# A third early projection tile, the sample rows' keys and values as one fp32 unit, and the first adaLN weights ahead of the constants

## The chip, the cores and the metric

One Trainium2 chip; the kernel runs one program on 8 cores, each with its own rows. A core has TensorE (PE, and its weight loads PEld), VectorE (DVE), ScalarE (ACT), GpSimd (POOL) and SyncE (SP), which work through their own instruction lists and meet at semaphores. The metric is the device time of the slowest core, in microseconds.

## The reference, cut to what matters

One transformer layer for 1024 prompt rows and 64 sample rows that share weights:

```
shift, scale, gate = split(silu(c) @ w_ada + b_ada)      # per sequence: one c for the prompt, one for the sample
h = x * (1 + scale) + shift
[qa|ka|va|ga|qb|kb|vb|gb|qi|ki|wi] = h @ w_in
oa = sliding-window attention(qa, ka, va)                # head group A
ob = attention(qb, kb, vb) over the 256 keys that an indexer (qi, ki, wi) scores highest    # head group B
y = [oa * silu(ga) | ob * silu(gb)] @ w_out
x = LayerNorm(ALPHA * x + gate * y)
```

Each core owns 128 prompt rows and 8 sample rows as queries, and computes the keys and values of all 1024 + 64 rows by itself. The indexer's keys decide which keys are taken, so the first projection is made more exact than a plain rounded product: it runs as three products of rounded halves (high x high, high x low, low x high).

## The kernel before, in words

**Input phase, 8 blocks.** The 2048 input features are 8 blocks `p` of two slices of 128 (`NP`, `PK`). For block `p`, SP loads four adaLN chunks of 1 MB (`ada`), one chunk of first-projection weights (`first`, 1.1 MB) and the transposed input of all rows (`in_x_t`, 1.1 MB, two buffers `xs`). Chunks go through a ring of 6 buffers (`RING`): SP issues a chunk when the one six before it has been used (L404 to L417), so its list is strictly in order. TensorE multiplies `c` by the adaLN chunks (`mod_step`, L1005; four 32-column strips of the array at once), DVE and TensorE turn the result into per-feature shift and scale (`mod_rows`, `mod_turn`, `mod_columns`), ACT applies them to the input (`modulate`, L478), DVE splits the modulated input into a high and a low half (`split_h`, L728 and L730, both for one slice), ACT and POOL do so with the weights (`hi_of` L469, `lo_of` L389), and POOL copies the 136 query rows aside (`keep_rows`, L649).

**Units.** Block `p` then is 14 units (`UNITS`): nine of 320 columns (one for each of 8 prompt tiles, one for the 64 sample rows), two of 260 (indexer queries), three of 256 (window keys and values of two prompt tiles and the sample rows). A unit is six matmuls into one of 4 PSUM banks (L1032 to L1034: three products for each of two slices); DVE adds it to the sum in SBUF (`keep`, L743) and so frees the bank. Ahead of them stands one small fp32 unit with the core's 8 sample queries (`own_sample_unit`, L1049), which reads POOL's copy. DVE's list for block `p` is: the small unit's sum, then keep 0, 1, ...; the modulation of block `p+1` is computed between the units of block `p` (`ROW_UNIT`, `TURN_UNIT`), and the two slices of its input are split after keep 7 and keep 10 (`SPLIT_UNITS`), so DVE sits in those splits while TensorE's banks fill.

**Between blocks 6 and 7** TensorE multiplies 14 of the 16 feature slices of the first two of 32 projection tiles (`EARLY_T`, `project`, L1126); the last two slices follow after block 7. In block 7, transposes of the indexer's keys and queries ("sides", `AFTER_UNIT`) stand after units 8, 10, 12 and 13, in PSUM banks 6 and 7 in turn. A side's bank is free when ACT has copied it out and, for keys, DVE has copied it a second time into the upper 64 partitions (`high_keys`, L751). TensorE waits for that before it writes the bank again:

```
if before >= 0:
    pe.wait_ge(side_read, before + 1)
    if SIDE_LIST[before] in KEY_SIDES:
        pe.wait_ge(keys_high, KEY_SIDES.index(SIDE_LIST[before]) + 1)
```

**Tile phase.** The other tiles follow; the indexer's logits are interleaved with tiles 2 and 3 (`SIDE`), ACT and DVE turn them into scores, and DVE runs 32 rounds of a top-k over 1024 keys (L903, L905), with steps of the window attention between given rounds (`TOPK_BETWEEN`). TensorE does its part of such a step after given tiles (`STEP_AT`), and DVE waits for it there. Then come the sample's top-k, head group B's attention (from the first L1203 on), the output projection (L1160) and the layer norm.

SP's list at the start: `c_t` and three constants for the bias lines (L400 to L402), then the chunks. After the second projection tile's chunk it issues four loads of constants (L444, `more_loaded`), for which the first side, POOL and DVE wait.

## Time and profile before

| | us |
|---|---|
| median of 2 runs (480.99 to 482.47) | 481.73 |
| the profiled execution's own time | 481.8 |
| its span on the slowest core, core 3 (cores: 477.8 to 480.0) | 480.0 |
| PE busy / DVE busy / ACT busy / POOL busy | 433.0 / 288.4 / 142.0 / 102.0 |

The span is the time from the first to the last instruction of a core; 1.8 us of the execution's time lie around it. Matmuls are pipelined, so a busy PE is not PE at its peak, and an fp32 matmul stands in the trace as two records. The "chain of waits" is the chain of work that ended last, followed back from the last instruction to what released it. Lines such as L1126 are lines of the kernel before.

### The profile page before, as it was taken

How to read it: one execution, taken by the hardware profiler on the slowest of the kernel's cores; microseconds unless marked ns; L12 is line 12 of the kernel's file. 1: busy time of each engine (PE TensorE's matmuls, PEld its weight loads, DVE VectorE, ACT ScalarE, POOL GpSimd, SP SyncE). 2: the span in 40 equal slices, each digit the busy share in tenths (PEclk: the TensorE clock that was granted, in tenths of full speed). 3: DMA queues.
4: the chain of work that ended last, by engine and by line, in shares of the span. 5: the costliest groups of instructions: out<-in, count | busy, mean ns of one | idle time of the engine just before them, and what ended most of it. 6: DMA issues, size and time to landing. Idle time of an engine off the chain costs nothing.

```text
span 480.0 us, 10071 instructions; the slowest of 8 cores (477.8 to 480.0 us)
## 1 busy us (share of the span) xinstructions
PE 433.0 (90%) x4241; PEld 360.9 (75%) x4241; DVE 288.4 (60%) x563; ACT 142.0 (30%) x278; POOL 102.0 (21%) x95
## 2 busy tenths in 40 slices
PE   5439798898997999999999999999999999999990
PEld 1228687786877799669999899998555548999990
DVE  3153654736558355589999998799685541212226
ACT  1042240422404130542212532210856544100114
POOL 0012350522506310040011131100233121002711
PEclk9759899998999999999999999999999999999996
DMA  7999999999999993685999999977799877099503
GB/s 198 325 341 330 337 331 330 344 334 334 343 335 341 337 336 136 193 242 188 271 300 298 313 260 272 252 246 262 197 284 311 313 266 260 16 330 334 201 0 93
DMA packets 25180, 128.78 MB, mean 268 GB/s; under 512 B 2992, under 2 KB 10112, under 8 KB 10672
## 3 DMA queue, kind: packets, MB, share of 16 engines
q1 hardware_dynamic: 19088, 121.87, 75.7%
q10 hardware_dynamic: 6048, 6.28, 7.4%
q8 instruction: 33, 0.54, 0.4%
q14 instruction: 11, 0.09, 0.1%
HBM read 126.48 MB, written 1.66 MB: 267 GB/s over the span
## 4 chain that ended last, share of the span: by engine, by line
PE 63%; DMA 19%; DVE 10%; issue 3%; ACT 3%; SPq 1%; POOL 1%; DVEq 0%
PE psum L1126 21%; DMA rows_plain<-in_x_t 19%; PE psum L1160 12%; PE psum L1230 4%; PE psum L1005 4%; PE psum L1032 3%; PE psum L1168 3%; PE psum L1256 3%; PE psum L1033 2%; PE psum L1034 2%; DVE rows_plain L905 2%; DVE kept L903 2%; PE psum L1203 2%; PE psum L1101 2%; DVE rows_rounded L728 2%
## 5 line engine op out<-in xcount | busy, mean ns | idle before, releaser
L1126 PEld LDWEIGHTS psum<-kept 128*128 128x128 f32 x1024 | 120.6, 190 | 8.7 <-issue 7.7
L1126 PE MATMUL psum<-kept 128*128 128x136 f32 x1024 | 125.0, 281 | 0.0
L1032 PE MATMUL psum<-weights_rounded,rows_rounded 128*128 128x320 f32 (+3 forms) x224 | 73.8, 330 | 16.6 <-DVE kept L743 10.7
L743 DVE TENSOR_TENSOR kept<-kept,psum 128x320 f32<-128x320 f32 (+3 forms) x98 | 43.4, 459 | 50.0 <-PE psum L1034 49.9
L1033 PE MATMUL psum<-weights_rounded,rows_rounded 128*128 128x320 f32 (+3 forms) x224 | 68.6, 306 | 0.0
L1034 PE MATMUL psum<-weights_rounded,rows_rounded 128*128 128x320 f32 (+3 forms) x224 | 68.4, 305 | 0.0
L1032 PEld LDWEIGHTS psum<-weights_rounded,rows_rounded 128*128 128x128 f32 (+1 forms) x224 | 41.6, 186 | 26.6 <-issue 10.9
L1160 PE MATMUL psum<-scoring_plain,kept 128*128 128x136 f32 x512 | 60.5, 279 | 0.0
L1160 PEld LDWEIGHTS psum<-scoring_plain,kept 128*128 128x128 f32 x512 | 59.7, 190 | 0.3 <-issue 0.3
L675 POOL TENSOR_SCALAR weights_plain<-weights_plain,kept 128x256 f32<-128x256 f32 (+3 forms) x34 | 26.5, 786 | 146.2 <-DVE kept L871 76.6
L389 POOL TENSOR_TENSOR weights_rounded<-kept,weights_rounded 128x1096 fp32r<-128x1096 f32 x14 | 35.7, 2575 | 93.0 <-ACT weights_rounded L469 93.0
L903 DVE MAX8 kept<-rows_plain 128x8 f32<-128x1024 f32 (+1 forms) x50 | 52.8, 1057 | 1.2
L905 DVE MATCH_REPLACE8 rows_plain<-kept,rows_plain 128x1024 f32<-128x1024 f32 (+1 forms) x50 | 52.0, 1041 | 0.0
L469 ACT ACTIVATE weights_rounded<-kept 128x1096 fp32r<-128x1096 f32 x16 | 17.0, 1111 | 89.6 <-DMA kept<-in_w_first 89.6
L1033 PEld LDWEIGHTS psum<-weights_rounded,rows_rounded 128*128 128x128 f32 (+1 forms) x224 | 41.8, 187 | 0.2
L1005 PE MATMUL psum<-kept 128*2 128x128 f32 x1024 | 37.4, 290 | 5.0 <-DMA kept<-in_w_ada_first 3.9
L1034 PEld LDWEIGHTS psum<-weights_rounded,rows_rounded 128*128 128x128 f32 (+1 forms) x224 | 41.7, 186 | 0.2
L478 ACT ACTIVATE rows_plain<-rows_plain,kept 128x896 f32<-128x896 f32 (+2 forms) x48 | 28.9, 681 | 35.8 <-DMA rows_plain<-in_x_t 29.2
L1005 PEld LDWEIGHTS psum<-kept 128*2 128x2 f32 x1024 | 24.7, 88 | 14.6 <-issue 7.2
L564 ACT ACTIVATE weights_plain<-psum 128x512 f32<-128x512 f32 x42 | 23.3, 595 | 41.3 <-PE psum L1230 37.7
L553 ACT ACTIVATE weights_plain<-weights_plain,kept 128x257 f32<-128x257 f32 (+3 forms) x34 | 27.4, 812 | 14.6 <-DVE kept L845 10.3
L943 DVE SCALAR_TENSOR_TENSOR rows_plain<-psum,kept,scoring_plain 128x8 f32<-128x8 f32 (+1 forms) x32 | 7.7, 283 | 36.3 <-PE psum L1160 36.3
(176 smaller groups left out, 429.2 us busy)
## 6 DMA issues: line engine op xcount, KB each, us to landing
kept<-in_w_tiles SPq DMA_DIRECT2D x48, 1024.0 KB, 9.6
kept<-in_w_ada_first SPq DMA_DIRECT2D x32, 1024.0 KB, 16.5
kept<-in_w_ada_gate SPq DMA_DIRECT2D x16, 1024.0 KB, 8.0
rows_plain<-in_x_t SPq DMA_DIRECT2D x8, 1096.0 KB, 23.5
kept<-in_w_first SPq DMA_DIRECT2D x8, 1096.0 KB, 20.4
weights_plain<-bias_lines ACTq DMA_DIRECT2D x16, 256.0 KB, 9.6
scoring_plain<-in_x_rows ACTq DMA_DIRECT2D x1, 1088.0 KB, 10.6
kept<-in_consts SPq DMA_DIRECT2D x1, 992.5 KB, 10.8
```

What stands on the lines that cost most here:

```text
L389: engine.tensor_tensor(w_lo[v % SS], raw, w_hi[v % SS].bitcast(F32), ALU.subtract).then_inc(lo_ready, 1)
L478: ins = act.activation(x[:, i, a:b], x[:, i, a:b], ACT.Identity, bias=m[:, i, w:w + 1], scale=m[:, PK + i, w:w + 1])
L553: ins = act.activation(v, v, ACT.Exp, scale=-1.0, bias=stat[:, i, w:w + 1], accum_out=stat[:, i, 2 + w:3 + w])
L743: dve.tensor_tensor(dst, dst, src, ALU.add).then_inc(kv_read, 1)
L903: dve.max(top, sc).then_inc(step, 1)
L905: dve.match_replace(sc, top, sc, TAKEN).then_inc(step, 1)
L1005: ins = pe.matmul(bank(6 + p % 2)[32 * j:32 * j + 2, 0:P], c_t[:, 2 * k:2 * k + 2], w[:, P * j:P * j + P], start=(k == 0), stop=(k == KT - ...
L1032: pe.matmul(Z, hi, w_hi[f][:, c:c + n], start=(i == 0), stop=False)
L1033: pe.matmul(Z, hi, w_lo[f][:, c:c + n], start=False, stop=False)
L1034: ins = pe.matmul(Z, lo, w_hi[f][:, c:c + n], start=False, stop=(i == PK - 1))
L1126: ins = pe.matmul(tile_psum(t)[:, 0:ROWS], w[:, P * k:P * k + P], h_rows[:, k, :], start=(k == 0), stop=(k == KT - 1))
L1160: ins = pe.matmul(out_psum(t)[:, 0:ROWS], w[:, P * k:P * k + P], mixed[:, k, :], start=(k == 0), stop=(k == KT - 1))
```

## The change

- `c_t` and the three line constants are issued by ACT instead of SP, so SP's first load is the first adaLN chunk; TensorE builds the bias lines before it waits for silu(c).
- The sample rows leave the three-product units. Their 576 columns become one fp32 unit per block (`sample_unit`): columns 0 to 287 on the left half of the array, 288 to 575 on the right half, from the unsplit modulated input and the unrounded weights, four matmuls and one keep of 128 x 288. In the last block DVE moves the lower half's results to their places with two copies (`smp_moved`). Twelve units are left per block.
- The small fp32 unit of the own sample rows reads the modulated input itself, not POOL's copy; `modulate` does the sample columns first and signals them (`hs_ready`).
- The splits come after keeps 7 and 9; a ring slot and an input buffer are also held until the sample unit has run.
- `EARLY_T` is 3: tile 2's first 14 slices too run between blocks 6 and 7, in bank 6. The sides of block 7 all use bank 7; their order is ki 0, ki 4, small, qi, after units 6, 8, 10 and 11. The logits start in tile 3, and the four constant loads follow the third tile's chunk; their wait moves to the second side.

```diff
-X_AT = [P * s for s in range(OWN)] + [X_ROWS + OWN_S, X_SMP]
-UNITS = [(s, 0, KVB) for s in range(SLOTS + 1)] + [(OWN, KVB + KVA + i * 2 * QW, 2 * QW) for i in range(2)] \
-    + [(s, KVB, KVA) for s in (PREV, OWN, SMP)]
+X_AT = [P * s for s in range(OWN)] + [X_ROWS + OWN_S]
+HALF_S = (KVB + KVA) // 2
+UNITS = [(s, 0, KVB) for s in range(SLOTS)] + [(OWN, KVB + KVA + i * 2 * QW, 2 * QW) for i in range(2)] \
+    + [(s, KVB, KVA) for s in (PREV, OWN)]
-BLOCK_UNITS = NU + 1
+BLOCK_UNITS = NU + 2
-ROW_UNIT, TURN_UNIT = [2] * 6 + [8], [3] * 6 + [9]
-SPLIT_UNITS = [(7, 10)] * 6 + [(11, 13)]
-EARLY_T, EARLY_K = 2, KT - PK
+ROW_UNIT, TURN_UNIT = [2] * 6 + [7], [3] * 6 + [8]
+SPLIT_UNITS = [(7, 9)] * 6 + [(10, 11)]
+EARLY_T, EARLY_K = 3, KT - PK
...
-AFTER_UNIT = {8: ("ki", 0), 10: ("ki", 4), 12: ("qi",), 13: ("small",)}
+AFTER_UNIT = {6: ("ki", 0), 8: ("ki", 4), 10: ("small",), 11: ("qi",)}
-    | {divmod((EARLY_T + 2) * KT + 12 + 5 * n, KT): u for n, u in enumerate([("ssum",), ("ka",), ("own_v",), ("kb", 0), ("kb", 4)])}
+    | {divmod((EARLY_T + 2) * KT + 12 + 3 * n, KT): u for n, u in enumerate([("ssum",), ("ka",), ("own_v",), ("kb", 0), ("kb", 4)])}
-SIDE_BANKS = {("ki", 0): (6,), ("ki", 4): (7,), ("qi",): (6,), ("small",): (7,), ("ssum",): (0, 1), ("ka",): (2,), ("own_v",): (3,),
+SIDE_BANKS = {("ki", 0): (7,), ("ki", 4): (7,), ("small",): (7,), ("qi",): (7,), ("ssum",): (0, 1), ("ka",): (2,), ("own_v",): (3,),
...
     def tile_psum(t):
-        return bank(TILE_BANK + t % 2)
+        return bank(6) if t == EARLY_T - 1 else bank(TILE_BANK + t % 2)
...
     def _(sp):
-        sp.dma_start(c_t, io["c_t"]).then_inc(c_loaded, 16)
-        for dst, name in ((relb, "rel_bias"), (onehot, "onehot"), (onehot_s, "onehot_s")):
-            sp.dma_start(dst, io[name]).then_inc(line_loaded, 16)
...
                     sp.wait_ge(lo_ready, PK * (m + 1))
-                    sp.wait_ge(kv_done, BLOCK_UNITS * m + 1)
+                    sp.wait_ge(kv_done, BLOCK_UNITS * m + 2)
...
                 sp.wait_ge(h_kept, PK * (p - 1))
+                sp.wait_ge(kv_done, BLOCK_UNITS * (p - 2) + 2)
...
     def _(act):
+        act.dma_start(c_t, io["c_t"]).then_inc(c_loaded, 16)
+        for dst, name in ((relb, "rel_bias"), (onehot, "onehot"), (onehot_s, "onehot_s")):
+            act.dma_start(dst, io[name]).then_inc(line_loaded, 16)
...
-                for w, a, b in ((0, 0, X_SMP), (1, X_SMP, X_ROWS + OWN_S), (0, X_ROWS + OWN_S, XC)):
+                for w, a, b in ((1, X_SMP, X_ROWS + OWN_S), (0, 0, X_SMP), (0, X_ROWS + OWN_S, XC)):
                     ins = act.activation(x[:, i, a:b], ...)
+                    if a == X_SMP:
+                        ins.then_inc(hs_ready, 1)
...
         for p in range(NP):
+            keep_in(p, BLOCK_UNITS * p, qiw_s, QW)
+            keep_in(p, BLOCK_UNITS * p + 1, kvb[:, SMP, 0:HALF_S], HALF_S)
+            if p == NP - 1:
+                dve.wait_ge(kv_read, BLOCK_UNITS * p + 2)
+                dve.tensor_copy(kvb[0:SAMPLE, SMP, HALF_S:KVB], kvb[SAMPLE:P, SMP, 0:KVB - HALF_S])
+                dve.tensor_copy(kva[0:SAMPLE, 2, :], kvb[SAMPLE:P, SMP, KVB - HALF_S:HALF_S]).then_inc(smp_moved, 1)
...
+        def sample_unit(p):
+            w = ring[CHUNK_AT["first", p] % RING]
+            v = BLOCK_UNITS * p + 1
+            if p:
+                pe.wait_ge(kv_read, v + 1 - KV_BANKS)
+            for i in range(PK):
+                for h in range(2):
+                    c = W1 * i + HALF_S * h
+                    ins = pe.matmul(bank(v % KV_BANKS)[SAMPLE * h:SAMPLE * h + SAMPLE, 0:HALF_S], xs[p % 2][:, i, X_SMP:X_ROWS], w[:, c:c + HALF_S],
+                                    start=(i == 0), stop=(i == PK - 1), tile_position=(0, SAMPLE * h))
+            ins.then_inc(kv_done, 1)
...
             if n == 0:
-                pe.wait_ge(more_loaded, 16 * MORE)
...
             elif u == ("ki", 4):
+                pe.wait_ge(more_loaded, 16 * MORE)
...
         for p in range(NP - 1):
             own_sample_unit(p)
+            sample_unit(p)
...
+        pe.wait_ge(h_kept, EARLY_K)
         for t in range(EARLY_T):
+            if t == EARLY_T - 1:
+                pe.wait_ge(mod_ready, NP - 1)
             project(t, 0, EARLY_K)
         own_sample_unit(NP - 1)
+        sample_unit(NP - 1)
```

## Rows read from the trace of the kernel before

**Rows 1.** page, 40 slices of the span: busy tenths of the DMA engines
```profile
DMA  7999999999999993685999999977799877099503
```

**Rows 2.** stages: stretch, PE, PEld, DVE, ACT, POOL busy, clock, DMA, GB/s
```profile
160.00:180.00 20.00, 20.00 (x221) 17.15 (x219) 9.09 (x17) 5.74 (x8) 6.33 (x4) 1.00 0.99 337
...
240.00:300.00 60.00, 60.00 (x517) 56.53 (x516) 57.59 (x102) 17.41 (x53) 11.93 (x17) 1.00 0.99 288
```

**Rows 3.** chain of waits in order of time: start, length, what
```profile
146.05 1.87 ACT rows_plain L478 x3
...
155.08 0.38 PE psum L1032
...
173.17 6.49 PE psum L1126 x56
...
179.66 0.56 PE psum L1049 x16
...
193.78 0.93 PE psum L1126 x8
...
194.74 1.13 PE psum L1101 x4
...
340.88 0.66 PE psum L1230 x4
```

**Rows 4.** core 7: chain of waits at the early tiles; its span
```profile
171.22 6.49 PE psum L1126 x56
core 7: 478.0 us, clock 0.988
```

**Rows 5.** DVE in the top-k: the rows with idle time ahead
```profile
292.98 0.17 DVE L843 COPY weights_plain<-kept 128x2 f32<-128x2 f32 x1 [1.20 <-PE psum L1188]
...
302.21 0.24 DVE L843 COPY weights_plain<-kept 128x2 f32<-128x2 f32 x1 [0.35 <-PE psum L1188]
...
311.29 0.29 DVE L884 TENSOR_TENSOR scoring_plain<-psum,rows_plain 128x128 f32<-128x128 f32 x1 [2.73 <-PE psum L1245]
```

**Rows 6.** SP's loads in order of time: start, length, engine, line
```profile
0.74 0.39 SPq L400 DMA_DIRECT2D kept<-in_c_t  x1
2.57 2.14 SPq L417 DMA_DIRECT2D kept<-in_w_ada_first  x4
```

**Rows 7.** DVE in order of time between blocks 5 and 6
```profile
151.49 1.14 DVE L743 TENSOR_TENSOR kept<-kept,psum 64x320 f32<-64x320 f32 x3
...
152.56 0.71 DVE L728 CAST rows_rounded<-rows_plain 128x1096 fp32r<-128x1096 f32 x1
```

**Rows 8.** chain of waits, blocks 6 and 7; DVE's two last keeps
```profile
167.94 0.29 PE psum L1032
...
168.96 0.33 PE psum L1005 x8
...
187.51 0.15 PE psum L1032
...
192.63 0.42 DVE L743 TENSOR_TENSOR kept<-kept,psum 128x256 f32<-128x256 f32 x1
...
193.32 0.41 DVE L743 TENSOR_TENSOR kept<-kept,psum 64x256 f32<-64x256 f32 x1 [0.27 <-PE psum L1034]
```

**Rows 9.** loads of projection tiles issued from 140 to 200 us
```profile
DMA to landing us min/median/max: 6.8/13.5/18.7
```

**Rows 10.** sides of block 7: chain of waits, then ACT, DVE
```profile
188.39 0.44 PE psum L1076 x4
...
188.86 0.59 ACT L506 ACTIVATE scoring_plain<-psum 64x512 f32<-64x512 f32 x1 [14.40 <-PE psum L1076]
...
190.05 0.68 DVE L751 COPY scoring_plain<-psum 64x512 f32<-64x512 f32 x1
```

**Rows 11.** chain of waits: matmuls on alternating halves of the array
```profile
355.02 1.90 PE psum L1256 x32
```

**Rows 12.** core 3 entering block 4: stretch, PE busy, clock, DMA, GB/s
```profile
110.00:120.00 10.00, 8.07 (x99) 0.83 0.99 332
```

More of the change, by code:

```diff
@@ L293, in build @@
     modrow_ready, mod_turned, b_ready, mod_ready = (count(n) for n in ("modrow_ready", "mod_turned", "b_ready", "mod_ready"))
-    h_ready, h_hi, h_split, h_kept = (count(n) for n in ("h_ready", "h_hi", "h_split", "h_kept"))
+    hs_ready, h_ready, h_hi, h_split, h_kept = (count(n) for n in ("hs_ready", "h_ready", "h_hi", "h_split", "h_kept"))
     kv_done, kv_read = count("kv_done"), count("kv_read")
     wi_ready = count("wi_ready")
-    kv_stored = count("kv_stored")
+    kv_stored, smp_moved = count("kv_stored"), count("smp_moved")
     more_loaded = count("more_loaded")
@@ L509, in side @@
             elif u[0] == "qi":
+                act.activation(cols(wis, 2), cols(qiw, QW)[:, :, P:QW], ACT.Copy, scale=IDX_HEADS ** -0.5)
                 ins = act.activation(qit, cols(B, P), ACT.Copy)
@@ L733, in keep, with keep_in @@
             s, c, n = UNITS[u]
-            v = unit_at(p, u)
-            rows = SAMPLE if s == SMP else P
-            dst = kvb[0:rows, s, 0:n] if c == 0 else kva[0:rows, s - PREV, :] if c == KVB else qiw[:, c - KVB - KVA:c - KVB - KVA + n]
-            src = bank(v % KV_BANKS)[0:rows, 0:n]
+            dst = kvb[:, s, 0:n] if c == 0 else kva[:, s - PREV, :] if c == KVB else qiw[:, c - KVB - KVA:c - KVB - KVA + n]
+            keep_in(p, unit_at(p, u), dst, n)
+        def keep_in(p, v, dst, n):
+            src = bank(v % KV_BANKS)[:, 0:n]
             dve.wait_ge(kv_done, v + 1)
@@ L792, in _ @@
                     high_keys(AFTER_UNIT[u - 1])
-        high_keys(("small",))
         dve.wait_ge(kv_read, NP * BLOCK_UNITS)
@@ L1021, in kv_unit @@
                 pe.wait_ge(lo_ready, PK * (p + 1))
-                if p == 0:
-                    pe.wait_ge(lines_ready, 1)
             if v >= KV_BANKS:
                 pe.wait_ge(kv_read, v + 1 - KV_BANKS)
-            rows = SAMPLE if s == SMP else P
-            Z = bank(v % KV_BANKS)[0:rows, 0:n]
+            Z = bank(v % KV_BANKS)[:, 0:n]
             for i in range(PK):
@@ L1030, in kv_unit @@
                 a = X_AT[s]
-                hi, lo = xh[p % 2][:, i, a:a + rows], xl[p % 2][:, i, a:a + rows]
+                hi, lo = xh[p % 2][:, i, a:a + P], xl[p % 2][:, i, a:a + P]
                 pe.matmul(Z, hi, w_hi[f][:, c:c + n], start=(i == 0), stop=False)
@@ L1048, in own_sample_unit @@
                     c = W1 * i + KVB + KVA + QW * j
-                    ins = pe.matmul(bank(v % KV_BANKS)[32 * j:32 * j + OWN_S, 0:QW], h_rows[:, PK * p + i, 0:OWN_S], w[:, c:c + QW],
+                    ins = pe.matmul(bank(v % KV_BANKS)[32 * j:32 * j + OWN_S, 0:QW], xs[p % 2][:, i, X_ROWS:X_ROWS + OWN_S], w[:, c:c + QW],
                                     start=(i == 0), stop=(i == PK - 1), tile_position=(0, 32 * j))
+            ins.then_inc(kv_done, 1)
[9 more added lines that the diff above has]
+                                    start=(i == 0), stop=(i == PK - 1), tile_position=(0, SAMPLE * h))
             ins.then_inc(kv_done, 1)
@@ L1062, in side @@
             elif u == ("ki", 4):
+                pe.wait_ge(more_loaded, 16 * MORE)
                 pe.wait_ge(kv_read, unit_at(NP - 1, OWN) + 1)
+            elif u == ("small",):
+                pe.wait_ge(smp_moved, 1)
             elif u == ("qi",):
-                pe.wait_ge(kv_read, unit_at(NP - 1, 10) + 1)
+                pe.wait_ge(kv_read, unit_at(NP - 1, 9) + 1)
             elif u == LOGITS[0]:
@@ L1130, in _ @@
         lines()
+        pe.wait_ge(c_silu, 1)
         for k in range(KT):
```

15 lines of the change are left out of this document (4 added, 11 removed).

## The prediction

> **What bounds the kernel now.** I read the page's row of the DMA engines first [rows 1]: full from the second to the fifteenth slice, which is the input phase. Then the stages [rows 2]: from 160 to 180 us TensorE is busy 20.00 of 20 us, and in the top-k stage DVE is busy 57.59 of 60 beside a full TensorE. So three limits follow each other: loads, then TensorE, then TensorE and DVE nearly level. The chain of waits in order of time [rows 3] says where one hands over: the input of block 6 lands at 146.05, its first unit runs at 155.08, and from there the chain is TensorE's own work: block 6 to 173.17, the two early tiles to 179.66, block 7 to 193.78, the first logit at 194.74, and on through the tiles. Whatever TensorE saves or wastes between 155 and 194 us should thus show at the end. Core 7 bears this out without any change of code: it begins its early tiles 1.95 us before core 3 (171.22 against 173.17) and ends 2.0 us before it [rows 3, 4].
>
> The top-k stage holds a second condition. DVE waits there for TensorE 1.20 + 0.35 + 2.73 = 4.28 us [rows 5]. If the logits come later by s, DVE can make up for at most 4.28 us of it; if TensorE's steps come earlier relative to the logits, those waits shrink first. At 340.88 [rows 3] a chain through DVE's scores releases TensorE again, so an end earlier by d needs both engines earlier by d.
>
> **The change, part by part** (negative is earlier).
>
> *First chunk ahead of the constants.* SP's first chunk is issued at 2.57, its first load at 0.74 [rows 6]. The chunk takes that place: -1.83. With the engines full until after block 7's input [rows 1], the whole stream moves with its start. Not more, since nothing can be issued before 0.74; at the least 0, if the constants on ACT's queue take back what they left, or if the bias lines come later. The bias lines stand before the first block's modulation; and on ACT the four issues stand ahead of silu(c), which is wanted only after those lines; a delay there is covered by the wait for the first input, and if that cover were gone the loads would still arrive earlier. A ring slot also waits for the sample unit now, which stands right behind the small unit: nothing.
>
> *Entry into block 6.* DVE splits the input between its keeps. Three keeps lie between the two splits, 151.49 to 152.56 [rows 7], 1.07 us; two will: -0.36. The small unit and the sample unit of block 6 now run during the second split, where TensorE waits for DVE; they cost nothing as long as they fit there. The extra keep of 128 x 288 also comes after the splits and nobody waits for it. Bounds: 0 to -0.7 (two keeps fewer).
>
> *Block 6.* Both sample units leave TensorE's path. The wide one takes 167.94 to 168.96, 1.02 us; the narrow one, by DVE's keeps before and after it (192.63 to 193.32 in block 7), 0.69 [rows 8]: -1.71. At the least -1.02, if the wait for the modulation of block 7 replaces the narrow one.
>
> *Third early tile.* An early tile is 28 of the 56 records, 3.25 us [rows 3]. It moves from after the logits to before block 7: nothing for TensorE's total. It does delay the logits by 3.25, and by 0.46 more for the tile's last two slices (half of 0.93, rows 3). Splits, modulation and SP's queue behind it gain time. The four constant loads move behind the third tile's chunk on SP, and TensorE, POOL and DVE wait for them; issued at about 160 us and taking even the longest 18.7 us seen for a load of that stretch [rows 9], they are there 9 us before the second side wants them: nothing.
>
> *Block 7.* Here the removed units count in full, and so does the new one: the wide unit 187.51 to 188.39, 0.88 [rows 8, 10], the narrow one 0.69. For the new unit the nearest form is the attention's matmul on alternating halves: 32 records of 128 columns in 1.90 us [rows 11], 59 ns each; 8 records of 288 columns are 8 x 59 x 2.25 = 1.07 us. If the halves did not overlap, a full-array record of 136 columns, 0.116 us [rows 3], gives 8 x 0.116 x 2.12 = 1.97; if they overlapped as four strips do (16 records of 130 columns in 0.56 us, rows 3), 0.62. I take 1.07, as its shape is the same. One more change between strip widths: the first matmul after such a change takes 0.29 against 0.15 [rows 8], so 0.14. In sum -0.88 - 0.69 + 1.07 + 0.14 = -0.36.
> The Trainium skill, page "TensorEngine Tiling (Array Packing)", section "Tiling Modes", says that changing the tiling mode, not merely the tile, drains TensorE. By it every block has one more drain here; the 0.14 us fits it, and without it the sum would be 0.14 lower.
>
> *One bank for the sides of block 7.* Before, banks 6 and 7 alternate and I find no wait. Now each side waits until ACT has copied the one before it (0.59 us, within the next unit) and DVE has made the second copy, 0.68 us [rows 10], behind a keep of about 0.42 [rows 8]. From the end of the first side TensorE is back after a wide and a narrow unit, 0.88 + 0.70 = 1.58 (0.70 for a narrow one, as above); DVE's copy ends after 0.88 + 0.42 + 0.68 = 1.98: a wait of 0.40. Third side: two narrow units, 1.40, against 0.70 + 0.42 + 0.68 = 1.80: 0.40. Last side: one narrow unit, 0.70, against 0.70 + 0.42 and a short copy: 0.42 at the least. That is 1.2 without any passing of semaphores; with two or three hops in each I take 2.0, and 2.8 as the upper end. Behind the waiting TensorE stand all later units and the logits.
>
> *Elsewhere.* DVE's two moving copies in block 7 come while TensorE is in the first unit, with banks to spare. The new waits ahead of the early tiles (POOL's copies, bank 6 free after block 6's modulation) are met by then. Sides placed every 3 instead of 5 slices move nothing in total.
>
> **Sum.** -1.83 - 0.36 - 1.71 - 0.36 + 2.0 = -2.26 for TensorE from the logits' tile on. The logits come at -2.26 + 3.25 + 0.46 = +1.45, at about 196.2. DVE starts 1.45 later and meets TensorE's steps 2.26 earlier, 3.71 closer, so 0.57 of its 4.28 us of waiting is left and TensorE still sets the pace. The end moves by 2.26: 481.8, the profiled execution's own time, becomes 479.5. That time stands at the median of the runs (481.73), so no correction.
>
> **The rivals.**
> *A, the forecast*, 479.5; with each term between its bounds, 478.0 to 480.8. Chance 0.54.
> *B, the sides hide after all* (short hops, DVE early): the 2.0 us vanish. TensorE gains 4.26, DVE's logits come 0.55 earlier and all 4.28 of its waits go, 4.83, so TensorE rules: 477.5. For it: DVE is less than half busy from 160 to 180 us [rows 2]. Against it: the order of DVE's list is fixed, with a keep ahead of each copy. Chance 0.16.
> *C, the front part does not arrive*: either the stream starts earlier but block 6 does not (481.8 - 0.43 = 481.4), or the slowest core's clock falls on entry into block 6. Core 3 had that at block 4: 110 to 120 us at 0.83, between 1.2 and 2.4 GHz, after TensorE had waited for DVE's splits [rows 12]; 0.17 x 10 = 1.7 us lost, there hidden by loads, in block 6 not: 481.2. The new order makes TensorE wait in that place too, in two pieces. Chance 0.14.
> The Trainium skill, page "TensorE: Matmul & The Clock Gate", section "Part 1: The HAM clock gate (the "warmup" mystery)", says that throttled is the default state and activity releases it; the row agrees, and a core that waits in block 6's entry is exposed.
> *D, slower: tile 2's weights come late.* TensorE takes them at 173.17 - 3.90 + 6.49 = 175.8 and waits ahead of block 7, so all stands still. Their load is issued when block 7's second adaLN chunk has been used, about 159.5 (half of block 6's 13 us of interleaved units after 152.9). With the median 13.5 us [rows 9] they land at 173.0, in time; with the longest, 18.7, at 178.2, 2.4 late. From 2.26 late on the kernel is slower than before: 482.0, and 483 if the stream runs a further microsecond behind. For it: the engines are full there. Against it: the four constant loads no longer stand ahead of this chunk. Chance 0.12.
> The rest, 0.04, is for what I don't see.
>
> **The numbers.** Predicted 479.5. A measurement of this kernel can tell about 2% from no change, 9.6 us; all cases lie inside it. The range for 8 in 10 leaves out B's lower part, with its terms at their low bounds, and D's upper: 477.0 to 482.5. Faster by over 2%: 0.02, within: 0.95, slower: 0.03.
>
> **What would show it.** First adaLN chunk issued near 0.74 and block 6's input landing 1.8 us earlier; block 6 from first unit to early tiles 16.4 instead of 18.1 us; the sample unit about 1.1 us in block 7; waits of 0.4 to 0.9 us ahead of sides two to four; first logit near 196.2; DVE's waits in the top-k down to some 0.6 us; clock at 1.00 from block 6 on. A wait for a load ahead of the third early tile, sides without waits, or a top-k in which DVE never waits and ends late would prove me wrong.

## The result: slower by half a percent, and the profile after

The changed kernel took 485.25 us as the median of its runs, beside 482.31 us for the kernel before on the same chip; the ratio is 1.0057 with a 95% interval of 1.004 to 1.0074. Forecast was 479.5 us in 477.0 to 482.5. The profiled execution took 484.95 us, with a span of 483.2 on core 7, where before it was 480.0 on core 3. (Ratios here come from undisturbed executions alone; the median over all can lie higher, as for experiment e3.)

PE (TensorE), DVE (VectorE), ACT (ScalarE) and POOL (GpSimd) are named as in the rows. I read the same views in the same order as before. First the chain of waits of core 7 in order of time (start, length, what), which answers to [rows 3]:

```profile
145.61 1.87 ACT rows_plain L479 x3
...
152.24 2.12 PE psum L1063 x8
...
171.03 9.73 PE psum L1142 x84
...
220.12 1.75 DVE scoring_plain L829 x2
221.90 1.24 DVE kept L908
...
236.16 1.21 DVE rows_plain L910
...
239.64 3.97 PE psum L1142 x32
```

Up to 171 us the chain runs through the places that were forecast: the input of block 6, the sample unit (L1063), the early tiles, now 84 records in 9.73 us and without a wait for a load. Then comes something that was not in the chain before: from 220 to 238 us it runs through DVE's score steps and the first rounds of the top-k, and hands back to TensorE at 239.64. The waits of TensorE on this core between 176 and 345 us say where (who waited, for whom, us in all, times, longest):

```profile
PE psum L1131 <- DVE scoring_plain L829: 1.7, 1, 1.7
PE psum L1142 <- ACT rows_plain L543: 1.5, 1, 1.5
PE psum L1098 <- DVE kept L759: 0.9, 1, 0.9
PE psum L1092 <- DVE scoring_plain L757: 0.7, 1, 0.7
PE psum L1100 <- DVE scoring_plain L757: 0.6, 1, 0.6
```

In the kernel before, TensorE has no wait in this stretch. The last three rows are the sides of block 7 on their one bank. L1131 is the sample sum, held up by DVE's last score step. L1142 is the tenth projection tile: it needs a bank that ACT has to read out first, and ACT stands in its list at the first exp, waiting 6.65 us for DVE's first in-between step, as its row says (start, length, engine, line, and in brackets the idle time ahead and what ended it):

```profile
238.27 0.51 ACT L556 ACTIVATE weights_plain<-weights_plain,kept 128x257 f32<-128x257 f32 x1 [6.65 <-DVE kept L850]
```

The waits of DVE from the top-k's start (221 to 345 us, core 7) answer to [rows 5]:

```profile
DVE scoring_plain L889 <- PE psum L1267: 2.6, 1, 2.6
DVE kept L873 <- ACT weights_plain L556: 1.2, 1, 1.2
DVE psum L865 <- PE psum L1225: 0.7, 1, 0.7
```

The waits of 1.20 and 0.35 us ahead of its in-between scores are gone; the third of [rows 5], 2.73 us, is still there as 2.6. What ends it is TensorE's own stream (core 7, chain of waits in order of time):

```profile
304.80 0.63 PE psum L1210 x4
...
306.61 7.42 PE psum L1142 x64
314.03 0.61 PE psum L1267 x8
```

From the end of the first row to the end of the last it is 9.2 us, as long as between the same two products in the kernel before (302.06 to 311.26), and from 239.70 to 314.60 us TensorE is busy 74.90 of 74.90 us. So TensorE comes late to this product because it was held up ahead of 239.64, not because of anything that the product itself needs.

The span can be cut into six pieces. The table sets the slowest core of each execution side by side, in us.

| piece | before, core 3 | after, core 7 | moved | forecast |
|---|---|---|---|---|
| input of block 6 lands | 146.05 | 145.61 | -0.44 | -1.83 |
| from there to the early tiles | 27.12 | 25.42 | -1.70 | -2.07 |
| the early tiles | 6.49 | 9.73 | +3.24 | +3.25 |
| block 7 to the first logit | 15.08 | 17.56 | +2.48 | +2.10 |
| first logit to top-k | 21.84 | 23.58 | +1.74 | 0 |
| top-k to the end | 263.42 | 261.30 | -2.12 | -3.71 |
| span | 480.0 | 483.2 | +3.2 | -2.26 |

The misses are 1.39, 0.37, 0.38, 1.74 and 1.59 us; together with the rounding of the tiles' row they make the 5.46 us between forecast and result.

### The profile page after: what moved, and what is told of

Read it like the earlier page. It is cut to its first block, busy times and chain, and to the rows that moved or that the text cites. A ratio compares the mean times of both kernels' runs of the same rounds, so it can differ in the third digit from the quotient of the medians.

```text
span 483.2 us, 10002 instructions; the slowest of 8 cores (478.4 to 483.2 us)
## 1 busy us (share of the span) xinstructions
PE 427.5 (88%) x4209; PEld 352.7 (73%) x4209; DVE 287.2 (59%) x557; ACT 141.3 (29%) x278; POOL 100.2 (21%) x95
## 4 chain that ended last, share of the span: by engine, by line
PE 61%; DMA 17%; DVE 14%; issue 3%; ACT 3%; POOL 1%; ACTq 0%; SPq 0%; DVEq 0%
PE psum L1142 17%; DMA rows_plain<-in_x_t 15%; PE psum L1182 12%; PE psum L1009 5%; PE psum L1252 4%; DVE rows_plain L910 4%; DVE kept L908 4%; PE psum L1033 3%; PE psum L1190 3%; PE psum L1278 3%; PE psum L1034 2%; PE psum L1035 2%; DMA scoring_plain<-in_onehot_s 2%; PE psum L1225 2%; PE psum L1117 2%
## 5 line engine op out<-in xcount | busy, mean ns | idle before, releaser
L1142 PEld LDWEIGHTS psum<-kept 128*128 128x128 f32 x1024 | 120.6, 190 | 10.4 <-issue 7.7
L1142 PE MATMUL psum<-kept 128*128 128x136 f32 x1024 | 125.3, 281 | 1.5 <-ACT rows_plain L543 1.5
L749 DVE TENSOR_TENSOR kept<-kept,psum 128x320 f32<-128x320 f32 (+3 forms) x98 | 42.4, 450 | 56.2 <-PE psum L1035 49.6
L1033 PE MATMUL psum<-weights_rounded,rows_rounded 128*128 128x320 f32 (+2 forms) x192 | 63.3, 330 | 7.8 <-DVE weights_rounded L390 3.9
L1034 PE MATMUL psum<-weights_rounded,rows_rounded 128*128 128x320 f32 (+2 forms) x192 | 58.6, 305 | 0.0
L1035 PE MATMUL psum<-weights_rounded,rows_rounded 128*128 128x320 f32 (+2 forms) x192 | 58.5, 305 | 0.0
L1033 PEld LDWEIGHTS psum<-weights_rounded,rows_rounded 128*128 128x128 f32 x192 | 37.1, 193 | 18.7 <-issue 11.0
L479 ACT ACTIVATE rows_plain<-rows_plain,kept 128x72 f32<-128x72 f32 (+2 forms) x48 | 28.9, 680 | 30.2 <-DVE kept L722 22.3
L1034 PEld LDWEIGHTS psum<-weights_rounded,rows_rounded 128*128 128x128 f32 x192 | 37.3, 194 | 0.0
L1035 PEld LDWEIGHTS psum<-weights_rounded,rows_rounded 128*128 128x128 f32 x192 | 37.0, 193 | 0.0
```

The source lines that it names most:

```text
L479: ins = act.activation(x[:, i, a:b], x[:, i, a:b], ACT.Identity, bias=m[:, i, w:w + 1], scale=m[:, PK + i, w:w + 1])
L749: dve.tensor_tensor(dst, dst, src, ALU.add).then_inc(kv_read, 1)
L1033: pe.matmul(Z, hi, w_hi[f][:, c:c + n], start=(i == 0), stop=False)
L1034: pe.matmul(Z, hi, w_lo[f][:, c:c + n], start=False, stop=False)
L1035: ins = pe.matmul(Z, lo, w_hi[f][:, c:c + n], start=False, stop=(i == PK - 1))
L1142: ins = pe.matmul(tile_psum(t)[:, 0:ROWS], w[:, P * k:P * k + P], h_rows[:, k, :], start=(k == 0), stop=(k == KT - 1))
```

## The experiments

Four theories were on the table after the two traces.
**Theory 1**: the third tile brings the logits so much later that DVE's chain (scores, top-k, in-between steps) sets the pace instead of TensorE. **Theory 2**: the loss is the waits of the sides on one bank. **Theory 3**: it is the changed start, since the constants now land late. **Theory 4**: it is POOL, which adds the mask to the bias tables beside DVE's last score steps.

Every kernel was timed in five rounds beside the kernel before. The pieces are of the slowest core of each profile; the ranges over all eight cores are narrow and stand in the text where they matter.

| kernel | ratio to before, interval | first logit to top-k | top-k to end |
|---|---|---|---|
| changed kernel | 1.0057 [1.004, 1.0074] | 23.6 | 261.3 |
| e1, two tiles | 0.9994 [0.9969, 1.0018] | 21.5 | 263.3 |
| e2, all steps earlier | 1.0087 [1.006, 1.0114] | 23.7 | 263.6 |
| e3, masking held | 1.0008 [0.9978, 1.0039] | 21.5 | 261.1 |
| e4, start as before | 1.0081 [1.0056, 1.0106] | 24.0 | 261.1 |
| e5, two tiles, two banks | 0.9938 [0.9916, 0.9959] | 21.9 | 263.1 |
| e6, sample unit only | 0.9942 [0.9923, 0.9962] | 21.5 | 263.6 |
| e7, first step earlier | 1.0049 [1.0028, 1.007] | 23.5 | 260.7 |
| e8, third tile only | 1.0104 [1.0078, 1.0129] | 23.8 | 261.2 |
| e9, tables first | 1.0106 [1.0072, 1.0141] | 23.1 | 261.1 |
| e10, first step and masking | 1.0014 [1.0, 1.0027] | 21.5 | 260.6 |
| e11, 31 rounds, three tiles | 1.0029 [1.0013, 1.0045] | 23.0 | 259.4 |
| e12, 31 rounds, two tiles | 0.9925 [0.9907, 0.9942] | 21.5 | 263.5 |

**e1: two early tiles again.**

```diff
-EARLY_T, EARLY_K = 3, KT - PK
+EARLY_T, EARLY_K = 2, KT - PK
-        return bank(6) if t == EARLY_T - 1 else bank(TILE_BANK + t % 2)
+        return bank(TILE_BANK + t % 2)
...
-            if t == EARLY_T - 1:
-                pe.wait_ge(mod_ready, NP - 1)
-... 12 + 3 * n
+... 12 + 5 * n
```

> Only the third early tile is taken back (two tiles between blocks 5 and 6, the constants' loads one tile earlier, the later sides 5 steps apart as before); the sides stay on bank 7 alone, the start and the sample unit stay changed. Theory 1 (the third tile makes the logits 3.25 us later, so that VectorE's chain of scores, top-k and its first in-between step sets the pace and TensorE waits 1.7 to 2.0 us ahead of the sample sum and 1.5 us at the tenth projection tile): the first logit comes at about 194.6 instead of 198.3 us on the slowest core, both waits are gone, and the time falls by 3.2 us, 485.2 to about 482.0, a ratio to the kernel before of 1.000. Theory 2 (the 2.16 us of waits for one bank are the loss): those waits stay, the time stays within 0.5 us of 485.2, ratio 1.006. Theory 3 (the changed start is the loss): also 485.2.

The two tiles stand between blocks 6 and 7, as in the kernel before. Measured: 0.9994. The first logit comes at 194.1 on the slowest core (core 0) and TensorE's waits from 176 to 345 us are those of the sides alone:

```profile
PE psum L1098 <- DVE kept L759: 0.9, 1, 0.9
PE psum L1092 <- DVE scoring_plain L757: 0.7, 1, 0.7
PE psum L1100 <- DVE scoring_plain L757: 0.6, 1, 0.6
```

In DVE's waits the row of the in-between scores is back (L848 on TensorE, 1.7 us in two). All that was put on the third tile goes with it, 3.0 us by the ratios; theories 2 and 3 as the whole loss fall.

**e2: DVE's in-between steps one round earlier.**

```diff
-TOPK_BETWEEN = {5: (0,), 9: (1,), 13: (2,), 19: (3,), 21: (4,), 24: (5,), 26: (6,), 29: (7,), 31: (8,)}
+TOPK_BETWEEN = {4: (0,), 8: (1,), 12: (2,), 18: (3,), 20: (4,), 23: (5,), 25: (6,), 28: (7,), 30: (8,)}
```

> The changed kernel with all three early tiles; only VectorE's in-between steps of the top-k come one round (2.6 us) earlier where they can (after rounds 4, 8, 12, 18, 20, 23, 25, 28, 30 instead of 5, 9, 13, 19, 21, 24, 26, 29, 31). Theory 1: ScalarE's first exp, and with it its read of the eighth tile, comes 2.6 us earlier, TensorE's wait of 1.5 us at the tenth tile is gone, the 1.7 us ahead of the sample sum stay, and the time falls by 1.5 us to about 483.7, ratio 1.003. Theories 2 and 3: nothing in the front part is touched, 485.2, ratio 1.006.

Measured: 1.0087, no gain. The forecast of theory 1 failed, and the rows of the slowest core (core 1; PE from 176, DVE from 220, to 345 us) say how:

```profile
PE psum L1225 <- DVE kept L867: 2.6, 1, 2.6
PE psum L1131 <- DVE scoring_plain L829: 1.8, 1, 1.8
...
DVE scoring_plain L889 <- PE psum L1267: 2.7, 1, 2.7
DVE weights_plain L848 <- PE psum L1210: 2.0, 2, 1.6
```

The wait at the tenth tile is gone as expected. But DVE now comes to its later steps before TensorE has their scores and products, and waits 2.0 and 2.7 us there. And since the last step now stands after round 30 and rounds 0 to 31 are run, one round of 2.6 us follows the last of these waits, where in the changed kernel none does. TensorE pays just that, 2.6 us, at the second scores of block-b heads (L1225). So ACT's reading of tiles is one place where DVE's lateness arrives, not the only one: behind DVE's last wait for TensorE, its chain to those scores has nothing to spare. In the changed kernel DVE's scores there are read out at 341.42 and TensorE goes on at 341.56, without a wait worth a row; the two are level there (core 7, DVE, then PE):

```profile
341.42 0.08 DVE L867 DVE_READ_ACCUMULATOR2_ANT kept<- 128x1 f32 x1
...
341.56 1.99 PE L1225 MATMUL psum<-rows_plain 64*128 64x512 f32 x8
```
Theory 1 was sharpened to a DVE chain that binds as far as those scores.

**e3: POOL's masking held until the scores are in.**

```diff
         pool.wait_ge(more_loaded, 16 * MORE)
+        pool.wait_ge(relu_used, 2 * len(LOGITS))
         for q in range(TAB_PAIRS):
             mask_tab(q)
```

> The changed kernel; only GpSimd's adding of the mask to the first four bias tables is held until VectorE has accumulated all index scores. Theory 4 (the tables land later than before, behind three projection tiles, and their masking runs beside VectorE's last score steps and makes them 2 us where they were 0.6 to 0.9): the sample score steps take 0.6 to 0.9 us again, the wait ahead of the sample sum falls from 1.7 to 2.0 us on the slowest cores to under 0.5, the top-k starts 1.7 us earlier, and the time falls by about 1.5 us to 483.7, ratio 1.003. Theory 1 without 4 (the lateness comes from the logits alone): no change, 485.2.

Measured: 1.0008. In the changed kernel (DVE on core 7 in order of time, then POOL):

```profile
218.00 2.12 DVE L827 TENSOR_SCALAR scoring_plain<-scoring_plain,kept 128x512 f32<-128x512 f32 x2
220.04 1.82 DVE L829 SCALAR_TENSOR_TENSOR scoring_plain<-scoring_plain,kept 128x512 f32<-128x512 f32 x2
...
217.19 3.92 POOL L648 TENSOR_TENSOR weights_plain<-weights_plain,kept 128x512 f32<-128x512 f32 x3 [2.72 <-DMA weights_plain<-bias_lines]
```

In this experiment, on its slowest core 4:

```profile
219.08 0.88 DVE L828 TENSOR_SCALAR scoring_plain<-scoring_plain,kept 128x512 f32<-128x512 f32 x2
219.87 0.94 DVE L830 SCALAR_TENSOR_TENSOR scoring_plain<-scoring_plain,kept 128x512 f32<-128x512 f32 x2
...
220.95 4.23 POOL L648 TENSOR_TENSOR weights_plain<-weights_plain,kept 128x512 f32<-128x512 f32 x4 [46.35 <-DVE scoring_plain L830]
```

Each of these rows holds an operation on 512 columns and one on 64. The same two steps take 1.82 instead of 3.94 us with POOL idle, and POOL's additions cost nothing where they now stand, beside the top-k. From the first logit to the top-k it is 21.4 to 21.5 us on every core, where the changed kernel had 21.8 to 23.8. Theory 4 holds, for 2.3 us by the ratios. The Trainium skill, page "SBUF — State Buffer", section "Who interferes with whom", says that a DVE instruction with two SBUF inputs contends with a GpSimd instruction that reads SBUF, that one in a 2-port mode (which `tensor_scalar` can enter) does too, and that whoever issues first then has the ports for the whole instruction while the other is blocked; the trace agrees in size, as the two pairs are longer by 1.24 and 0.88 us and one of POOL's additions there takes about 1.3 (3.92 / 3).

**e4: the start as before.** The four issues of `c_t` and the line constants go back from ACT to the head of SP's list.

```diff
     def _(sp):
+        sp.dma_start(c_t, io["c_t"]).then_inc(c_loaded, 16)
+        for dst, name in ((relb, "rel_bias"), (onehot, "onehot"), (onehot_s, "onehot_s")):
+            sp.dma_start(dst, io[name]).then_inc(line_loaded, 16)
```

> The changed kernel; only the start is as before: c_t and the three constants of the bias lines go first on the load queue, ahead of the first adaLN chunk. Theory 3 (the constants, on ScalarE's queue, land behind the chunks at 12.6 us, the lines run at 12.7 instead of 5.8 us and the first modulation is late): the lines run at about 6 us, the first modulate starts 1 us earlier than the 24.9 us of the changed kernel, and the time falls by 1 to 2 us to about 483.7. Theory 1: a later first chunk costs up to 1.8 us, so no gain: 485 to 487, ratio 1.006 or more. If the two cancel, 485.2 within 0.5.

Measured: 1.0081, against 1.0057 with the new start; the intervals overlap. The lines run at 5.2 us as theory 3 said, but nothing is won by that. Theory 3 falls. That the two starts come to nearly the same shows in the loads. The changed kernel's core 7 first (SP's queue, then the last constant as the chain of waits has it, then PE):

```profile
0.74 2.64 SPq L414 DMA_DIRECT2D kept<-in_w_ada_first  x4
...
5.02 18.20 SPq L414 DMA_DIRECT2D kept<-in_w_ada_first  x4
23.77 0.33 SPq L414 DMA_DIRECT2D kept<-in_w_first  x1
...
2.14 10.43 DMA scoring_plain<-in_onehot_s
...
12.70 1.43 PE L988 MATMUL psum<-scoring_plain 32*16 32x383 f32 x2 [12.70 <-DMA scoring_plain<-in_onehot_s]
...
17.95 5.75 PE L1009 MATMUL psum<-kept 128*2 128x128 f32 x128
```

Here, on core 2 of the experiment:

```profile
2.57 2.49 SPq L418 DMA_DIRECT2D kept<-in_w_ada_first  x4
...
21.70 0.33 SPq L418 DMA_DIRECT2D kept<-in_w_first  x1
...
10.47 1.89 PE L1010 MATMUL psum<-kept 128*2 128x128 f32 x32
```

The first chunk is requested 1.83 us earlier in the changed kernel, and block 1's weights 2.07 us later. The ring has six buffers; SP can only go on when TensorE has used an adaLN chunk, and TensorE starts on them at 17.95 instead of 10.47, since the bias lines stand ahead and their last constant lands only at 12.6, behind the chunks. Even so the stream is a little earlier with the new start: as means over the eight cores block 1's modulation starts at 46.0 us in the changed kernel, at 46.7 here and at 47.1 in the kernel before.

**e5: two tiles and two banks.** As e1, and

```diff
-SIDE_BANKS = {("ki", 0): (7,), ("ki", 4): (7,), ("small",): (7,), ("qi",): (7,), ...
+SIDE_BANKS = {("ki", 0): (6,), ("ki", 4): (7,), ("small",): (6,), ("qi",): (7,), ...
```

> As the kernel with two early tiles, and the four sides of block 7 alternate between banks 6 and 7 again. Theory 2 as the runs have left it (with two early tiles TensorE sets the pace, so its waits for the one bank count in full): the waits of 0.7, 0.6 and 0.9 us are gone, and the time falls by 2.2 us below that of two tiles on one bank, 481.3 to about 479.1, ratio to the kernel before 0.995. Rival (the waits lie beside another that would come anyway, the arrival of the constants or of VectorE's keeps): no change, 481.3, ratio 0.999.

Measured: 0.9938, below the kernel before; its best run of 477.38 us also lies below that kernel's 479.77. TensorE has no wait of its own between 176 and 345 us on the slowest core, and DVE waits for it in the top-k (core 5, 213 to 345 us):

```profile
DVE scoring_plain L889 <- PE psum L1265: 2.7, 1, 2.7
DVE weights_plain L848 <- PE psum L1208: 1.5, 2, 1.2
```

Against e1 the ratio falls by 0.0056, 2.7 us: the 2.2 us of waits for one bank count in full, as far as the intervals tell.

**e6: only the sample unit.** The diffs of e5 (with e1's) and e4 together.

> Two early tiles, two banks, and the start as before: what is left of the change is the sample rows as one fp32 unit (with its one keep, its order in the modulation and its place ahead of the other units). Prediction's step on the start (the first chunk 1.83 us earlier is worth 1.83 us): 1.8 us more than the kernel with the new start, 480.9, ratio 0.999. Theory 3 refuted, as the run with the start put back suggests (every core's input of block 6 lands 1.3 us earlier with either start): the same 479.1 as that one within 0.5 us, ratio 0.995.

Measured: 0.9942, the same as e5. What pays in the change is the sample unit alone, 2.8 us (0.0058 x 481); the start adds nothing that can be told.

**e7: the first in-between step alone one round earlier.**

```diff
-TOPK_BETWEEN = {5: (0,), 9: (1,), ...
+TOPK_BETWEEN = {4: (0,), 9: (1,), ...
```

> The changed kernel; only the first in-between step of the top-k is one round earlier (after round 4 instead of 5), the other steps stay. Theory 1 sharpened (from the start of the top-k VectorE has no idle time up to the second scores of the first block-b pair, 221.90 to 341.42, 119.5 us, and those release TensorE): TensorE's wait of 1.5 us at the tenth tile goes, and as much, 1.0 to 1.5 us, comes ahead of the second block-b scores; the time stays at 485.2, ratio 1.006. Rival (what binds is ScalarE's reading the tiles in order behind its first exp): the wait at the tenth tile goes and none comes back, 483.7, ratio 1.003.

Measured: 1.0049, between the two, and the interval holds both. The wait at the tenth tile is not gone but smaller, and a second, smaller one appears before the product of a later head (core 3, 176 to 360 us):

```profile
PE psum L1142 <- ACT rows_plain L540: 0.6, 1, 0.6
...
PE psum L1267 <- DVE scoring_plain L889: 0.3, 1, 0.3
```

From the top-k to the end it is 260.6 to 261.3 us on the eight cores, where the changed kernel had 261.2 to 261.6. So the place of the first step is worth some 0.5 us in this piece; the expected return of 1.0 to 1.5 did not happen, and the rival's full 1.5 was not won either. Nor was DVE without idle time from 221.90 to 341.42 us in the changed kernel, as the expectation has it: the wait of 2.6 us ahead of L889 lies in that stretch.

**e8: the third tile alone, added to the kernel before.** The later sides stand 3 steps apart; units and start stay.

```diff
-EARLY_T, EARLY_K = 2, KT - PK
+EARLY_T, EARLY_K = 3, KT - PK
-        return bank(TILE_BANK + t % 2)
+        return bank(6) if t == EARLY_T - 1 else bank(TILE_BANK + t % 2)
-SIDE_BANKS = {("ki", 0): (6,), ("ki", 4): (7,), ("qi",): (6,), ("small",): (7,), ...
+SIDE_BANKS = {("ki", 0): (7,), ("ki", 4): (7,), ("qi",): (7,), ("small",): (7,), ...
...
+            if t == EARLY_T - 1:
+                pe.wait_ge(mod_ready, NP - 1)
             project(t, 0, EARLY_K)
```

> The kernel before with nothing but the third early tile and what it needs (bank 6 for its sum, so the four sides on bank 7, the later sides 3 steps apart). The prediction's step (the third tile costs TensorE nothing, the one bank 2.0 us): 483.8, ratio 1.004, no wait behind the logits. Theory 1: the logits come 3.7 us later and those 2 us of waits more, VectorE's chain binds 1.6 us later than TensorE's own work did, and where the tables land late the score steps add 1 to 1.7 us: 485 to 487, ratio 1.007 to 1.011, with TensorE waits at the tenth tile.

Measured: 1.0104, as theory 1 said, against 1.004 by the prediction's step. The waits on core 2, from 176 to 345 us:

```profile
PE psum L1115 <- DVE scoring_plain L824: 1.7, 1, 1.7
PE psum L1126 <- ACT rows_plain L540: 1.5, 1, 1.5
PE psum L1076 <- DVE scoring_plain L751: 0.6, 1, 0.6
PE psum L1082 <- DVE scoring_plain L751: 0.6, 1, 0.6
```

The two behind the logits (L1115 and L1126) are the same as in the changed kernel, with not one line of the sample unit or the start in this one. On core 7, the slowest, the first of them is 1.9 us and the second does not appear.

**e9: the bias tables requested first**, instead of one behind each of the first four logits.

```diff
         act.wait_ge(kv_done, NP * BLOCK_UNITS)
+        for q in range(TAB_PAIRS):
+            load_tab(q)
         for t in range(EARLY_T):
             read_tile(t)
...
-                    if n < TAB_PAIRS:
-                        load_tab(n)
-                    elif n < TAB_PAIRS + 4:
+                    if TAB_PAIRS <= n < TAB_PAIRS + 4:
```

> The changed kernel; only the four first bias tables are requested right behind the last unit of block 7, ahead of the reading of the early tiles, instead of one behind each of the first four logits (199.5 to 206.0 us on the slowest core). Theory 4 with its cause (three early tiles free three 1 MB buffers at once, and the tables, requested behind these loads, take 14 us instead of 7 to land): the tables land within 10 us, their masking is over by 212 us, the time from the first logit to the top-k is 21.5 us on every core instead of 21.4 to 23.8, and the time falls as with the masking held, by 2 us to 483.2, ratio 1.001. Rival (the tables wait for the engines whatever their place in the order, since the loads follow within 2 us): masking ends after 214 us as before, 485.2, ratio 1.006.

Measured: 1.0106, no gain but a loss; a clear miss. On core 1, the slowest, POOL masks one table early but is done with the last only at 218.6 us, where it was done at 216.4 on the same core of the changed kernel and at 221.1 on its slowest, core 7. And TensorE pays for the four issues on ACT, which now reads the tiles later:

```profile
201.43 1.09 POOL L648 TENSOR_TENSOR weights_plain<-weights_plain,kept 128x512 f32<-128x512 f32 x1 [29.53 <-DMA weights_plain<-bias_lines]
...
216.98 1.58 POOL L648 TENSOR_TENSOR weights_plain<-weights_plain,kept 128x512 f32<-128x512 f32 x1 [1.24 <-DMA weights_plain<-bias_lines]
...
PE psum L1117 <- ACT rows_plain L543: 2.6, 1, 2.6
```

The tables take 16.4 us to land at the median although they were asked for ahead of the tiles. Being first in order does not help them. By core the medians are 8.2 to 18.0 us here, 9.5 to 14.7 in the changed kernel and 6.5 to 9.6 in the kernel before; why they are longer with three tiles is not settled. Three tile buffers come free at once with three early tiles, and loads of 1 MB follow at once; that these are the cause was only argued.

**e10: the diffs of e3 and e7 together.**

> The changed kernel with both remedies that helped, GpSimd's masking held and the first in-between step one round earlier; three tiles and one bank stay. From the first logit to the top-k 21.5 us, from the top-k's start to the end 260.7 us instead of 261.3. Theory 1 (three tiles put VectorE at the bound, and the remedies only take away what was added on top): 0.5 us below the run with the masking held, ratio 1.000, still not below the kernel with two tiles on one bank (0.999). Rival (collision and tile reading were the whole loss of the third tile): TensorE waits nowhere behind the logits, the end comes 259.8 us after the top-k's start, and the ratio is 0.998 or less.

Measured: 1.0014, as theory 1 said within the interval. The rival's 0.998 is excluded, and TensorE still waits 0.5 us at the tenth tile and 0.3 before a later product; the ratio lies above that of two tiles on the same one bank, with overlapping intervals.

**e11 and e12: one round less for DVE.** Both have e2's diff and the one below; e12 has those of e1 and e5 besides.

```diff
-        top_k(scores, top8, TOPK_P // 8, topk_step, TOPK_BETWEEN)
+        top_k(scores, top8, TOPK_P // 8 - 1, topk_step, TOPK_BETWEEN)
```

> The kernel with the in-between steps one round earlier, and its first top-k runs 31 rounds instead of 32 (the last eight of 256 keys are not taken: part of the computation is left out). Theory 1 sharpened (with three early tiles VectorE's chain from the top-k's start to the second block-b scores sets TensorE): the 2.6 us of wait that the earlier steps put ahead of the second block-b scores is gone, that of 1.7 us ahead of the sample sum on the slowest cores stays, and the time falls by 2.6 us, 486.7 to 484.1, ratio 1.003. Rival (VectorE has slack, other waits would come in its place): within 0.5 us of 486.7, ratio 1.009.

> The same 31 rounds and earlier steps in the kernel with two early tiles and two banks. Theory 1: there TensorE sets the pace and VectorE waits for it, so a round less only makes VectorE wait 2.6 us more: the time stays at 478.8, ratio 0.994. Rival (VectorE sets the pace with two tiles too): 2.6 us less, 476.3, ratio 0.989.

Measured: 1.0029 with three tiles, 0.9925 with two. With three tiles the wait ahead of L1225 is gone, TensorE waits nowhere behind the sample sum, and from the top-k to the end it is 259.4 to 259.7 us. Against e2 (1.0087) this is 2.8 us for a round of 2.6. But it is the round that e2 had put behind DVE's last wait for TensorE, and e2's order was not run with two tiles, so this difference does not tell three tiles from two.

Like with like are the changed kernel and e11, and e5 and e12: in all four no round follows the last in-between step, and in e11 and e12 one round less stands ahead of every step. With three tiles that is 1.0057 against 1.0029, 1.3 us (0.2 to 2.5 by an estimate from the two intervals), and TensorE's wait of 1.5 us at the tenth tile is gone. With two it is 0.9938 against 0.9925, within the intervals; the piece from the top-k to the end stays at 263.4 to 263.6 us (263.1 to 263.8 in e5), and DVE's waits grow instead (core 6, 213 to 345 us; 1.5 in e5):

```profile
DVE weights_plain L848 <- PE psum L1208: 3.9, 4, 2.3
```

So a round taken from DVE ahead of its steps gives back the wait at the tenth tile with three tiles, and nothing that can be told with two: with three tiles DVE holds TensorE up there, with two DVE waits for TensorE.

## Why the prediction was wrong, point by point

**The start (-1.83): wrong.** The first chunk is requested at 0.74 as forecast, but the stream moves by less than half of what was forecast. I had seen that the constants might take back what they left, and put it as a bound; the result came nearer to that bound than to the forecast. The means over eight cores of the moment block 6's input lands are 143.3 to 144.2 us in the ten profiles with the new start and 144.0 to 145.3 in the four with the old one, 0.7 us apart, and the time does not tell them apart (e5 and e6, and e4). The changed kernel lies 1.15 us ahead of the kernel before, and e4, with the old start, 1.4; so part of it comes from elsewhere in the change. The -0.44 of the table is that of the two slowest cores. The step that failed is "a delay there is covered by the wait for the first input": it is not the input alone that the lines delay, but TensorE's use of the chunks, and by it the freeing of the ring. That is read from the rows of e4; no run varied it alone. The Trainium skill, page "DMA: Bandwidth & Descriptors", section "Issuing engines are not separate DMA queues", says that loads issued by several engines run on the same DMA engines, interleave there, and save only the time to issue them; the trace agrees: the last constant, issued at 2.14 by ACT, landed 10.43 us later, where it took 3.67 (2.10 to 5.77) ahead of the chunks.

**Entry and block 6 (-2.07): right in mechanism and near in size**, -1.70 on the slowest core and -2.3 as a mean over the eight. The difference is the clock. On core 7 TensorE waited 3.38 us for DVE before block 6's first unit and then ran at a lower granted clock, 0.70 over five microseconds, between the levels of 1.2 and 2.4 GHz; on core 3 of the same execution, which waited 0.88 us, the clock stayed. Core 7 first, then core 3: the unit's row, and the stretch (busy us of PE, PEld, DVE, ACT, POOL, then clock, DMA share, GB/s):

```profile
151.54 0.70 PE L1050 MATMUL psum<-kept,rows_plain 128*8 128x130 f32 x16 [3.38 <-DVE kept L749]
...
150.00:155.00 5.00, 3.46 (x27) 1.86 (x28) 4.89 (x9) 0.00 (x0) 1.22 (x1) 0.70 1.00 335
...
148.46 0.63 PE L1050 MATMUL psum<-kept,rows_plain 128*8 128x130 f32 x16 [0.88 <-DVE kept L749]
...
150.00:155.00 5.00, 4.11 (x50) 3.08 (x49) 2.83 (x7) 0.00 (x0) 0.00 (x0) 1.00 0.99 316
```

Core 7's sample unit took 2.19 us there; on core 3 the same eight matmuls took 1.19. From the landing of the input to the early tiles core 3 needs 24.22 us and core 7 25.42. That part of rival C came true, for 1.2 us on two cores of eight; since the slowest core counts, the kernel pays it.

**The third tile: no load was late (rival D did not happen), and TensorE's own total did not change**: in e11, where TensorE waits nowhere behind the sample sum, the piece from the top-k to the end is 259.4, where the forecast's -3.71 gives 259.7. The step that failed is the next: "0.57 of its 4.28 us of waiting is left and TensorE still sets the pace". It set DVE's lateness against the sum of three waits, and these lie late, from 292.98 us on [rows 5]. Ahead of them TensorE itself now waits for DVE: 1.7 us at the sample sum on core 7 (gone in e3, so POOL's part), and 1.5 us at the tenth tile, by way of the bank that ACT has not read. It had no wait at either place before. What is handed over there makes TensorE's later steps late as well, so no later wait of DVE can take it up. Of the 4.28 us the first two waits, 1.55, were used up; the third stays at 2.6. The miss in this piece, 1.59 us, is the wait of 1.5 at the tenth tile. The same addition fits other runs: TensorE's waits behind the top-k's start are 1.4 us in e3, 0.8 in e10 and 0.9 in e7, which with 259.7 gives 261.1, 260.5 and 260.6; measured are 261.1, 260.6 and 260.7. The disproof named beforehand, a top-k in which DVE never waits and ends late, came in the main: the waits for scores are gone and it ends late, with one wait for a product left.

**Block 7 (+2.10): right in mechanism, 0.38 short.** +2.48. The sample unit took 1.12 us in the chain against 1.07 forecast, and the waits ahead of sides two to four 0.68, 0.62 and 0.86, 2.16 against 2.0. Rival B did not come, and e5 shows that these waits cost what they last.

**From the logits to the top-k: not in the forecast at all.** I had put the tables under no step. They land later, POOL masks them later, and its additions fall upon DVE's last score steps: up to 2.4 us on a core (23.8 against 21.4), taken away by e3.

So the sign was lost in three places of similar size: start 1.4 (0.7 by the means over the cores), POOL 1.7, DVE's slack 1.6, with 0.75 from clock and block 7. No rival held them together. Nor does case A's upper end of 480.8 follow from its bounds: the start at -1.83 with the others at their upper bounds (0, -1.02, +0.54 and 2.8) gives +0.49, 482.3, and with the start at 0 it is 484.1; the result lies above both. The single step that would have turned it is the third tile: with two tiles every kernel tried here was level or faster, with three every one was level or slower, e3 and e10 included. The one bank goes with it too: the third tile takes bank 6.

## What to carry to other kernels

Before moving work from behind a producer to ahead of it, do not add up the waits of the engine that consumes the result. Go through them in order of time, and look ahead of each for a place where the producer waits for the consumer, also by way of a third engine that has to free a buffer: what is late there makes the producer late too, and no later wait takes it up. Where two engines run level, try to take a round away from one of them in each version, at the same place in both: what the time does then tells whether that engine sets the pace there. And when small loads leave the head of a queue, look at who frees the buffers behind them, not only at when the first big load starts.

## What the runs showed of the hardware that I had not expected

- Two DVE operations, on 128 x 512 and 128 x 64 floats, take 0.88 us alone and 2.12 us beside POOL's additions on 128 x 512 floats; the same POOL additions beside the top-k cost DVE nothing: in e3 MAX8 takes 1.23 and MATCH_REPLACE8 1.21 us beside them and after them.
- A 256 KB table of small rows took 16.4 us to land although it was requested before 1 MB tiles that follow (e9, median of four on core 1); the medians in the kernel before are 6.5 to 9.6 us by core.
- From 30 to 40 us all eight cores of the changed kernel are granted 0.53 to 0.66, where in the kernel before six had 1.00 and two 0.58 and 0.61. The loads, with the DMA engines busy 0.98 to 1.00 there, hide it: block 1's modulation starts earlier all the same, at 46.0 against 47.1 us as means. At the sample sum it was not hidden: core 0 waited 1.97 us, ran at 0.57 from 221 to 225 us, and the sum's first two matmuls took 1.95 us; core 7 waited 1.75, stayed at 1.00 from 222 to 226, and they took 1.10.
